# Delta rule of a hybrid backbone: ten steps written out, and the attention matrix formed turned

**Profiler page.** The page is one execution under the profiler, slowest core; times in us unless marked ns, Lnnn a source line. Parts: engine busy times, 40 slices in busy tenths (PEclk is TensorE's granted clock), DMA queues, the critical chain, the costliest instruction groups (busy, mean ns, idle before and its releaser), DMA issues. The chain is left out here.

```text
span 4476.1 us, 76110 instructions
## 1 busy us (share of the span) xinstructions
PE 4002.6 (89%) x29996; PEld 2417.2 (54%) x29997; DVE 1756.2 (39%) x3767; ACT 780.1 (17%) x1662; POOL 511.2 (11%) x587
## 2 busy tenths in 40 slices
PE   5999898978879899999988988899887798999997
PEld 2444666557774444444433456676676643444443
DVE  3341516357666511111134324164665563111114
ACT  2100404122111111111112003042211121111111
POOL 0000000011103320111130000000111133101102
PEclk7999999989999999999988999899998999999998
DMA  8106100140003426875565011010100123767746
GB/s 315 62 5 254 39 1 15 34 189 4 4 10 129 154 91 227 310 281 204 202 226 188 0 32 39 0 34 15 40 3 4 50 94 131 272 254 280 289 165 253
DMA packets 168408, 548.12 MB, mean 122 GB/s; under 512 B 43584, under 2 KB 74712, under 8 KB 136314
## 3 DMA queue, kind: packets, MB, share of 16 engines
q1 hardware_dynamic: 119738, 376.01, 23.3%
q0 software_dynamic: 27936, 93.38, 5.8%
q10 hardware_dynamic: 20448, 74.46, 4.1%
HBM read 442.92 MB, written 100.87 MB: 121 GB/s over the span
## 5 line engine op out<-in xcount | busy, mean ns | idle before, releaser
L2457 PE MATMUL ps<-wgu_ex,hT 128*128 x1696 | 753.6, 598 | 12.3 <-issue 9.5
L2457 PEld LDWEIGHTS ps<-wgu_ex,hT 128*128 128x128 f32 x1696 | 317.9, 193 | 373.1 <-issue 373.1
L1554 PE MATMUL ps<-hT 64*64 64x64 f32 x10240 | 384.4, 227 | 68.2 <-DVE hT L1805 22.9
L1554 PEld LDWEIGHTS ps<-hT 64*64 64x64 f32 x10240 | 353.7, 142 | 93.3 <-issue 84.4
L2437 PE MATMUL ps<-wd_ex,hidT_moe 128*128 x848 | 381.7, 593 | 2.1 <-DVE hidT_moe L2531 2.1
L2525 DVE TENSOR_TENSOR hid_moe<-sg_moe,ps 128x256 f32<-128x256 f32 x106 | 44.7, 421 | 700.6 <-ACT sg_moe L2495 700.6
L1979 PE MATMUL ps<-w_out_gm,mixed 128*128 128x512 f32 x576 | 254.8, 601 | 1.8 <-ACT mixed L2052 1.8
L2437 PEld LDWEIGHTS ps<-wd_ex,hidT_moe 128*128 128x128 f32 x848 | 153.2, 191 | 155.5 <-issue 155.5
L1240 PE MATMUL ps<-hT,w_gd 128*128 128x512 f32 (+1 forms) x576 | 214.6, 534 | 10.3 <-DMA w_gd<-in_w_in 10.3
L451 PE MATMUL ps<-hT,w_hy 128*128 128x512 f32 (+1 forms) x480 | 197.2, 573 | 0.5 <-DMA w_hy<-in_w_in 0.5
L2517 DVE COPY y_moe<-ps 128x512 f32<-128x512 f32 x106 | 73.3, 692 | 302.4 <-PE ps L2437 302.4
(11 more groups left out here) (406 smaller groups left out, 5715.2 us busy)
## 6 DMA issues: line engine op xcount, KB each, us to landing
wgu_ex<-in_moe_gate SPq DMA_DIRECT2D x64, 1024.0 KB, 8.5
wgu_ex<-in_moe_up SPq DMA_DIRECT2D x64, 1024.0 KB, 10.8
wd_ex<-in_moe_down SPq DMA_DIRECT2D x64, 1024.0 KB, 12.9
y_dram<-y_moe ACTq DMA_DIRECT2D x106, 512.0 KB, 8.9
w_front<-in_w_ada SPq DMA_DIRECT2D x12, 2048.0 KB, 16.7
ada_wa<-in_w_ada SPq DMA_DIRECT2D x12, 2048.0 KB, 8.3
y_dram<-zero_gd SPq DMA_DIRECT2D x32, 512.0 KB, 15.0
x_dram<-x_mix ACTq DMA_DIRECT2D x18, 512.0 KB, 2.6
```

The lines of the kernel that those rows point to most:

```text
L1554: mm = nc.tensor.matmul(ps[RS[c], 2 * d + place[0], col:col + C], lhs(d, h, c), rhs(d, h, c), start=True, stop=True)
L2457: mm = nc.tensor.matmul(g.ps[:, 2 + q, :], xT[:, q, k, :], wgu[:, bass.ds(place, 1), :, k, :].rearrange("p o i n -> p (o i) n"), start=k = ...
```

**Old kernel.**

- time, median of 3 runs (lowest to highest): 4471.76 us (4462.64 to 4474.13)
- profiled execution: its own time, its span: 4477.94 us, 4476.1 us
- TensorE matmuls busy: 4002.6 us, 89% of the span
- VectorE busy: 1756.2 us, 39%
- ScalarE busy: 780.1 us, 17%
- GpSimd busy: 511.2 us, 11%
- mean granted TensorE clock: 0.943 of full
- TensorE idle behind the attention transposes of step 3, until VectorE's L1786: 0.62 us
- VectorE, two operations of L1767 (128x256, SBUF only) in step 3: 0.76 us

**Reference program.**

```python
GDN_CHUNK = 64
gcum = jnp.cumsum(gc, axis=-1)
tri = jnp.tril(jnp.ones((64, 64), bool))
decay = jnp.exp(jnp.where(tri, gcum[..., :, None] - gcum[..., None, :], NEG))
lmat = jnp.where(strict, jnp.einsum('nbhid,nbhjd->nbhij', kb, kc) * decay, 0.0)
tmat = triangular_solve(eye + lmat, eye)            # inverse, lower
u = tmat @ (vc * bc[..., None])
w = tmat @ (kb * jnp.exp(gcum)[..., None])
attn = jnp.einsum('nbhid,nbhjd->nbhij', qc, kc) * decay
q_dec = qc * jnp.exp(gcum)[..., None]

def step(state, xs_c):                              # one chunk of 64 tokens after another
    u_new = u_c - w_c @ state
    s_new = state * gl + kd_c.T @ u_new
    o = qd_c @ state + a_c @ u_new                  # a_c is attn
    return s_new, o
```

**Change tried.** The loop of steps 3 to 8 becomes straight code, so all ten steps are written out for every engine. The second Gram product is formed with its operands exchanged, which gives the turned matrix. It needs the decays of the other sign: VectorE makes `ET` from the exponents with one more operation per direction (times -1, and the minimum with the mask of the other direction), ScalarE takes its exponential, with two more activations a step, and VectorE multiplies `ET` with the Gram matrix. The 16 transposes of a step on TensorE go (the records show them as 32 matmuls). ScalarE's copy to `AtT` stays, now from SBUF.

```diff
-    DG, E, ..., wT, qdT = (... range(19))
+    DG, E, ..., wT, qdT, ET = (... range(20))
...
         body(1, 2, tiles_of(2))
-        body(2, 3, tiles_of(3))
-        with eng.Fori(0, NTL - 2) as i:
-            body(i + 3, i + 4, (i + 2, NTL - 3 - i))
+        for s in range(2, STEPS - 1):
+            body(s, s + 1, tiles_of(s + 1))
         body(STEPS - 1, None, None)
...
                 unit(d, GRAM, of(kT), of(kT))
-                unit(d, QK, of(qT), of(kT)).then_inc(gram_ready[d], 1)
+                unit(d, QK, of(kT), of(qT)).then_inc(gram_ready[d], 1)
...
             def levels(s):
-                for d in D2:
-                    wait_step(at_ready[d], s + 1)
-                    mm = by_z(d, ATT, of(At), eye)
-                mm.then_inc(att_turned, 1)
...
-    mm = nc.tensor.matmul(ps[RS[c], OP, col:col + C], AtT[RS[c], z, h, :], un[RS[c], h, :], start=False, stop=True)
+    mm = nc.tensor.matmul(ps[RS[c], OP, col:col + C], AtT[RS[c], z ^ c, h, :], un[RS[c], h, :], start=False, stop=True)
...
                     nc.scalar.activation(E[:, d], E[:, d], ACT.Exp).then_inc(e_ready[d], 1)
                 for d in D2:
+                    nc.scalar.activation(ET[:, d], ET[:, d], ACT.Exp).then_inc(et_ready[d], 1)
+                for d in D2:
                     act.wait_ge(lt_turned[d], s + 1)
...
-                act.wait_ge(att_turned, s + 1)
-                nc.scalar.copy(AtT[:], bank(ATT)).then_inc(att_ready, 1)
+                for d in D2:
+                    act.wait_ge(at_ready[d], s + 1)
+                wait(act, o_prod, 2 * s)
+                nc.scalar.copy(AtT[:], At[:]).then_inc(att_ready, 1)
...
                     for d in D2:
+                        V.scalar_tensor_tensor(out=ET[:, d], in0=E[:, d], scalar=-1.0, in1=mask(M["gd_allow"][:, 1 - d]), op0=ALU.mult, op1=ALU.min)
                         V.tensor_tensor(E[:, d], E[:, d], mask(M["gd_allow"][:, d]), ALU.min).then_inc(e_in[d], 1)
...
-                    V.tensor_tensor(At[:, d], E[:, d], at(d, QK), ALU.mult).then_inc(at_ready[d], 1)
+                    dve.wait_ge(et_ready[d], s + 1)
+                    wait(dve, att_ready, s)
+                    V.tensor_tensor(At[:, d], ET[:, d], at(d, QK), ALU.mult).then_inc(at_ready[d], 1)
```

More of the change, by code:

```diff
@@ L1466, in gdn_steps @@
     free = g.hT[:].rearrange("p k n -> p (k n)")
-    DG, E, kT, qT, L, At, LT, AtT, T, TT, X, tmp, vb, kbe, kd, qd, U, wT, qdT = (
-        free[:, i * 8 * C:(i + 1) * 8 * C].rearrange("p (d h n) -> p d h n", d=2, h=4) for i in range(19))
+    DG, E, kT, qT, L, At, LT, AtT, T, TT, X, tmp, vb, kbe, kd, qd, U, wT, qdT, ET = (
+        free[:, i * 8 * C:(i + 1) * 8 * C].rearrange("p (d h n) -> p d h n", d=2, h=4) for i in range(20))
     S = st.sb("S", [P, 4, C])
@@ L1471, in gdn_steps @@
     un = st.sb("un", [P, 4, C])
-    names = ("gathered scaled dg_ready gj_ready e_in e_ready kq_turned kq_ready gram_ready "
+    names = ("gathered scaled dg_ready gj_ready e_in e_ready et_ready kq_turned kq_ready gram_ready "
              "l_ready at_ready lt_turned lt_ready t_first t_next x_prod x_ready tt_prod t_ready").split()
-    (gathered, scaled, dg_ready, gj_ready, e_in, e_ready, kq_turned, kq_ready, gram_ready,
+    (gathered, scaled, dg_ready, gj_ready, e_in, e_ready, et_ready, kq_turned, kq_ready, gram_ready,
      l_ready, at_ready, lt_turned, lt_ready, t_first, t_next, x_prod, x_ready, tt_prod, t_ready) = ([st.sem(f"{n}{d}") for d in D2] for n in names)
```

**Estimate beforehand.** The prediction took the delta rule as bound by a chain going back and forth between TensorE and VectorE. It summed 4471.8 - 58 (writing out) + 14 (VectorE's pair) = 4428 us, 4407 to 4452 in 8 of 10 cases.

**After the run.** New time over old: 0.9918, so faster.

| | before | after |
|---|---|---|
| median | 4472.94 us (4462.64 to 4474.24, 4 runs) | 4434.65 us (4433.03 to 4435.70, 4 runs) |
| ratio to before, 95% interval | | 0.9918 (0.9902 to 0.9933) |
| profiled execution, span | 4476.1 us | 4433.9 us |
| TensorE matmuls busy | 4002.6 us | 3978.9 us |
| VectorE busy | 1756.2 us | 1778.7 us |

What follows compares the result with a forecast made beforehand.

Steps and rivals of the forecast that it cites:

- The loop costs by TensorE's restart behind the jump: Delta rule, head of each loop round: idle stretches without a releaser read as TensorE's instruction stream restarting behind the jump.
- The granted clock can't account for the long steps: Delta rule, looped against written-out steps: the clock can't explain the difference, mostly idle time without a releaser at round heads.
- Writing out takes 58 us off: Five looped steps per layer, written out: 5 x 5.96 us in layer 0 plus 5 x 5.68 in layer 1 go.
- The transposes save almost nothing: TensorE's transposes run while VectorE starts the inverse; TensorE idles 0.62 us right behind them, so dropping them saves almost nothing.
- VectorE's new pair: Two more operations per preparation: about 0.6 us delay in 18 woven steps, 11 us, plus 3 us in two first preparations.
- ScalarE's added exponentials: ScalarE in each preparation: the added exponentials end before the product that takes them; no time was added for them.
- The other side: Stalls come from fetching a longer instruction stream, so written-out middle steps stay slow; only VectorE's 14 us remain: 4486 us.

**Why the prediction was right.**

The forecast was 4428 us, 44 us less than before; measured were 4434.65 us, 38 us less. The main cause of the gain is that TensorE's ten jumps back, five in each layer, are gone. With TensorE's list alone written out, the kernel already took 4426.6 us beside 4467.3 us before, 40.7 of the 42.1 us that writing out all engines gave.

- **The loop costs by TensorE's restart behind the jump.** Right that TensorE's jump costs. The prediction took this from idle time without a releaser at the head of each round, and two runs settle it. With TensorE's list alone written out, the gain is there; with two steps in a round, only the steps behind a jump are long (40.0 us beside 33.1 to 35.0), and six of ten jumps saved bring 27.6 us. That what TensorE waits for is the fetch of its instructions is argued and not shown. The DMA queue that carries instructions fits: over the same five steps of layer 0 it moved 45 packets with the loop, 35 with the same work written out and 33 in the changed kernel. The Trainium skill says on its page Runtime: NRT & Kernel Launch, section Instruction fetch mechanics, that a taken branch to a target outside the window already fetched forces a DMA fetch of the target before the engine goes on. The trace agrees with such a stall: TensorE idled 3.43 and again 1.32 us behind one such jump of layer 0, and 4.17 and 2.56 us behind one of layer 1.
- **The granted clock can't account for the long steps, as most of the difference is idle time.** Half right. Steps 4 to 8 of both layers are 57.1 us shorter with the same work written out; 38.7 us of that are idle time, but 18.4 us are matmuls that pass faster, and in layer 0 these are 11.9 of 21.2 us. The granted clock there rises from 0.91 to 1.00. As the prediction took the whole spacing of the steps, its sum held both parts.
- **Writing out takes 58 us off.** The mechanism holds, the size is too large: alone it took off 42.1 us by the medians, and 52.2 us of delta rule by the profiled executions. Most of the gap is the execution that the rows came from. It took 4477.9 us, 10.7 us above the median of 4467.3, while the profiled execution with the steps written out took 4425.1 us, within 0.1 us of its median; of the kernel before at a middling time there is no trace. For the profiled executions the 58 us come close, partly by luck. The prediction took the steps that no jump back precedes for what a looped step becomes, 33.46 us in layer 0 and 36.08 in layer 1 (it called them written out, though the last of them was the first round of the loop); written out, steps 4 to 8 took 35.2 and 34.6. So layer 0 gave 21.2 us where 29.8 were forecast, and layer 1 gave 35.9 where 28.4 were. Two or three steps were too small a sample: straight code has irregular stalls of its own, such as 1.5 to 2.0 us without a releaser once in each of these steps of layer 0.
- **The transposes save almost nothing.** Right, within what can be measured. A kernel written out that keeps the transposes and makes the new decays beside them took 4435.6 us, the changed one 4434.65, and their delta rules take 779.9 and 780.7 us. Against their own runs of the kernel before the two differ by 6 us in favour of the changed kernel, so a gain of that size isn't ruled out. TensorE waited 0.62 us for VectorE right behind the transposes before; without them it waits 1.56 us. The work went and the wait grew.
- **VectorE's new pair costs 14 us, 0.6 us in each woven step.** Right in kind, a little high: 0.53 us in the one step read, and 10.4 us in all by the medians when the pair and its exponentials alone are added to the written-out kernel. ScalarE's added exponentials end before the product that takes them, as forecast: in step 3 at 1098.37 us, the product starting at 1099.48. With the loop kept, the turned matrix cost 17.6 us by the medians but 10.5 us of delta rule; in straight code 9.5 and 10.3 us. The profiled execution of the kernel before lay 10.7 us above its median, which can make the first two differ, but why the median price is higher in the loop stays open; the kernels with a loop of six rounds spread by 12 to 18 us, the written-out ones by 3 to 13.
- **The other side: written-out steps in the middle as slow as looped ones, 4486 us.** It did not come: steps 4 to 8 took 35.4 us each in both layers, beside 39.4 and 41.8 in the loop.

Gain and price were both put too high, and the two errors cancelled in part. The forecast was -58 + 14 = -44 us; the two parts measured -42.1 and, in straight code, +9.5 to +10.4, about -32 together, where the change itself measured -38 beside another set of runs of the kernel before. The medians of the kernel before in those sets were 4467.3 and 4472.9 us, which is that difference; had the change been set against the first, it would have measured -33.

**What to carry to other kernels.**

A hardware loop can cost TensorE a stall at each jump back. Here, with some 870 matmuls in a round, it was 4 to 5 us each by the medians; shorter bodies weren't tried. So a loop of six rounds in a stage that is bound by a chain through TensorE was worth writing out, or worth two steps in a round if the program must stay short (27.6 of 42.1 us). Look which engine's jump is paid for: it was TensorE's alone. Work moved from an engine that waits to the engine it waits for was a loss here, though two VectorE operations and two exponentials replaced 32 matmuls; price a change of that kind by the idle time ahead of the next dependent operation on the receiving engine. And where values steer the amount of work, as a router does, an experiment that changes values must be read in its own stage, not in the total.

**What the runs showed of the hardware.**

A jump back costs in two ways, by idle time and by slower matmuls behind it. In the kernel before, layer 0, these windows of TensorE follow the end of step 3 (length, busy time, granted clock, DMA share, GB/s):

```profile
1106.00:1110.50 4.50, 1.07 (x37) 1.00 0.02 4
1110.50:1113.40 2.90, 1.61 (x42) 0.70 0.03 6
1113.40:1116.40 3.00, 2.96 (x55) 0.50 0.02 5
1116.40:1120.00 3.60, 3.60 (x85) 0.71 0.00 0
1120.00:1128.00 8.00, 6.17 (x179) 1.00 0.02 4
```

TensorE idled 3.43 us behind the jump and 1.32 us soon after; the granted clock was 1.00 during the first, then fell, through a window of 0.70, to 0.50, which is the lower level of 1.2 GHz, and was back at 1.00 behind stretches in which TensorE was busy nearly throughout. Over steps 4 to 8 of layer 0 TensorE was busy 158.24 us for 4347 matmuls (36.4 ns each) at a mean clock of 0.91 with the loop, and 146.34 us for 4348 (33.7 ns each) at 1.00 with the same work written out. In both layers together slower matmuls are 18.4 of 57.1 us, idle time is the rest.

VectorE's operations with both inputs in SBUF (128x256) last 0.41 us alone and up to 0.83 us while GpSimd multiplies. In the changed kernel the shortest of L1762 took 410 ns and the median 829:

```profile
L1762 DVE TENSOR_TENSOR hT<-hT,gd_allow_gd x40: 410/829/831, 945.9 to 3472.9; 128x256 f32<-128x256 f32 x40
```

and GpSimd's own multiplications in step 3 stretch from 0.61 to 0.80 us as soon as VectorE's begin, while both engines start one every 0.75 us:

```profile
1094.15 0.62 POOL L1682 TENSOR_TENSOR hT<-x_gd,sc_gd 128x256 f32<-128x256 f32 x1
1094.72 0.80 POOL L1680 TENSOR_TENSOR hT<-x_gd,sc_gd 128x256 f32<-128x256 f32 x1
1095.48 0.79 POOL L1681 TENSOR_TENSOR hT<-x_gd,sc_gd 128x256 f32<-128x256 f32 x1
```

The Trainium skill, page SBUF — State Buffer, section SBUF: two separate sides, calls the port pair of the two engines "an **exclusive lock**, not a bandwidth split", which takes in VectorE operations with two SBUF inputs against a GpSimd operation that reads SBUF. The alternation in the trace agrees, and so does the price of the new pair: added alone to the written-out kernel it took about 1.4 us of VectorE's time in step 3 (0.91 us of idle time and 0.53 us of delay), not the 0.8 us of two lone operations.
